# A depthwise convolution on VectorE alone, and the heads' norm of a gated linear recurrence in four steps

### What is the reference?

```python
for l in range(2):                                # D_MODEL 1024, 8 heads of 128, 256 prompt + 8 sample tokens
    h = rmsnorm(x, norm1_g[l]) * (1 + sc1) + sh1
    zq, zf, zi, zg, za, zb, gate_a, gate_b = split(h @ w_in[l])
    o, s_out = gla_chunked(q, k, v, logf, s_hgrn[l])          # gated linear recurrence
    o = o * lax.rsqrt(jnp.mean(o * o, axis=-1, keepdims=True) + EPS)      # the heads' norm
    o = o.reshape(B, T, HG_V) * hg_norm_g[l] * silu(zg)
    y_a = o @ w_hg_out[l]
    u = za * sigmoid(zb)
    v, buf = causal_depthwise_conv(u, s_conv[l], conv_w[l], conv_b[l])    # 31 taps, 1024 channels
    v = silu(layernorm(v, conv_ln_g[l], conv_ln_b[l]))
    y_b = v @ w_conv_out[l]
    mixed = sigmoid(gate_a) * y_a + sigmoid(gate_b) * y_b
    x = x + g1 * (mixed @ w_o[l])
    h2 = rmsnorm(x, norm2_g[l]) * (1 + sc2) + sh2
    x = x + g2 * (swiglu(h2) if l == 0 else moe_swiglu(h2))   # 8 experts in layer 1
return rmsnorm(x, final_norm_g), new states
```

### Which lines change?

The convolution's tiles 6 and 7 go from POOL to VectorE, and POOL keeps only the copies and products for the samples. The four quarters of the sample states start one projection earlier, and between them the norm of the prompt's heads is done two heads at a time; the samples' norm follows as a chain of its own. A list says how many taps VectorE draws after each projection.

```diff
-    STAGES[31 + 2 * _u] = STAGES.get(31 + 2 * _u, []) + [("kv", _u)]
-    STAGES[33 + 2 * _u] = [("os", _u)]
-    STAGES[min(34 + 2 * _u, 39)] = STAGES.get(min(34 + 2 * _u, 39), []) + [("ot", _u)]
+    STAGES[30 + 2 * _u] = STAGES.get(30 + 2 * _u, []) + [("kv", _u)]
+    STAGES[31 + 2 * _u] = STAGES.get(31 + 2 * _u, []) + [("hn", _u)]
+    STAGES[32 + 2 * _u] = [("os", _u)]
+    STAGES[min(33 + 2 * _u, 38)] = STAGES.get(min(33 + 2 * _u, 38), []) + [("ot", _u)]
+STAGES[38].append(("hs",))
+CONV_STEPS = [0] * 16 + [6] * 7 + [4, 3, 4] + [8] * 12 + [3, 10]
...
-POOL_CONV = (6, 7)
-DVE_CONV = tuple(t for t in range(KT) if t not in POOL_CONV)
+DVE_CONV = tuple(range(KT))
...
@@ TensorE
+            def heads_sum(l, b):
+                pe.wait_ge(s_osq, 5 * l + b + 1)
+                ps = open_use(("hn", l, b, 0))
+                mm(ps[:, :], ones[:, :], ROOTS[b % 2].rearrange("p a n -> p (a n)")).then_inc(psum_full, 1)
+
+            def samples_sum(l):
+                pe.wait_ge(s_osq, 5 * l + 5)
+                ps = open_use(("hs", l, 0))
+                mm(ps[:, 0:HEADS * TS], ones[:, :], SROOTS.rearrange("p k b -> p (k b)")).then_inc(psum_full, 1)
...
-                pe.wait_ge(s_osq, l + 1)
-                for hd in range(HEADS):
-                    ps = open_use(("hn", l, hd))
-                    mm(ps[:, 0:T], ones[:, :], as_kt(X1)[:, hd, :]).then_inc(psum_full, 1)
@@ ScalarE
+            def heads_square(l, b):
+
+                act.activation(ROOTS[b % 2], V[:, 2 * b:2 * b + 2, 0:TP], ACT.Square).then_inc(s_osq, 1)
+
+            def heads_roots(l, b):
+                if b < 3:
+                    if b > 0:
+                        act.wait_ge(s_hv, 4 * l + b)
+                    heads_square(l, b + 1)
+                name = ("hn", l, b, 0)
+                ps = await_use(act, name)
+                view = ROOTS[b % 2].rearrange("p a n -> p (a n)")
+                freed(act.activation(view, ps[:, :], ACT.Ln, bias=eps_col[:, 0:1], scale=1.0 / P), name)
+                own_read(name)
+                act.activation(view, view, ACT.Exp, scale=-0.5).then_inc(s_hn, 1)
+
+            def samples_roots(l):
+                own_read(("ot", l, 3, 0))
+                act.activation(SROOTS, V[:, :, TP:T], ACT.Square).then_inc(s_osq, 1)
...
-                own_read(("ot", l, 3, 0))
-                act.activation(as_kt(X1), V, ACT.Square).then_inc(s_osq, 1)
-                for hd in range(HEADS):
-                    log_mean(("hn", l, hd), as_kt(X0)[:, hd, :], 1.0 / P)
-                act.activation(X0, X0, ACT.Exp, scale=-0.5).then_inc(s_hn, 1)
@@ POOL
-                for j in range(CW):
-                    win = ubuf[:, tiles, j:j + TP]
-                    tap = cw[:, tiles, j:j + 1].broadcast_to(shape)
-                    if j == 0:
...
-                    else:
-                        pool.wait_ge(s_pconv, taps[0])
-                        link(pool.tensor_tensor(prod, win, tap, ALU.mult))
-                        pool.tensor_tensor(acc, acc, prod, ALU.add).then_inc(s_pconv, 1)
-                    taps[0] += 1
-                    if j == SAMPLE_TAP:
-                        sample_operands()
@@ VectorE
+                def heads_scaled(b, l=l):
+                    dve.wait_ge(s_hn, 5 * l + b + 1)
+                    rows = V[:, 2 * b:2 * b + 2, 0:TP]
+                    link(dve.tensor_tensor(rows, rows, ROOTS[b % 2], ALU.mult))
+                    dve.sem_inc(s_hv, 1)
+                    for hd in (2 * b, 2 * b + 1):
+                        dve.scalar_tensor_tensor(V[:, hd, 0:TP], V[:, hd, 0:TP], par_of("hgn", l)[:, hd:hd + 1], SG[:, hd, 0:TP],
+                                                 ALU.mult, ALU.mult)
+
+                def samples_scaled(l=l):
+                    dve.wait_ge(s_hn, 5 * l + 5)
+                    rows = V[:, :, TP:T]
+                    link(dve.tensor_tensor(rows, rows, SROOTS, ALU.mult))
+                    link(dve.tensor_tensor(rows, rows, bc(par_of("hgn", l), 2, [P, HEADS, TS]), ALU.mult))
+                    dve.tensor_tensor(rows, rows, SG[:, :, TP:T], ALU.mult).then_inc(s_on, 1)
...
-                    if r >= 2 * KT:
-                        for _ in range(3 if r < 24 else 6):
-                            next(conv, None)
+                    for _ in range(CONV_STEPS[r]):
+                        next(conv, None)
 
                 dve.wait_ge(s_sgr, l + 1)
-                for _ in range(20):
-                    next(conv, None)
-                dve.wait_ge(s_hn, l + 1)
-                link(dve.tensor_tensor(V, V, as_kt(X0), ALU.mult))
-                for hd in range(HEADS):
-                    ins = dve.scalar_tensor_tensor(V[:, hd, :], V[:, hd, :], par_of("hgn", l)[:, hd:hd + 1], SG[:, hd, :],
-                                                   ALU.mult, ALU.mult)
-                ins.then_inc(s_on, 1)
                 for t in range(KT):
...
                     if t == MU_AFTER:
                         for _ in conv:
                             pass
-                        dve.wait_ge(s_pconv, (l + 1) * CW)
                         done(s_cv)
-                    for _ in range(9):
+                    for _ in range(8):
                         next(conv, None)
```

More of the change, by code:

```diff
@@ L54 @@
 for _u in range(4):
-    STAGES[31 + 2 * _u] = STAGES.get(31 + 2 * _u, []) + [("kv", _u)]
-    STAGES[33 + 2 * _u] = [("os", _u)]
-    STAGES[min(34 + 2 * _u, 39)] = STAGES.get(min(34 + 2 * _u, 39), []) + [("ot", _u)]
+    STAGES[30 + 2 * _u] = STAGES.get(30 + 2 * _u, []) + [("kv", _u)]
[4 more added lines that the diff above has]
+CONV_STEPS = [0] * 16 + [6] * 7 + [4, 3, 4] + [8] * 12 + [3, 10]
 MOD_STAGE = {(0, 1): (0, 1), (0, 3): (0, 2), (1, 1): (1, 2)}
-STAGE_BANKS = {"att": 4, "vt": 4, "kt": 4, "s0": 2, "o": 4, "s1": 2, "kvs": 1, "kv": 4, "os": 1, "ot": 1}
+STAGE_BANKS = {"att": 4, "vt": 4, "kt": 4, "s0": 2, "o": 4, "s1": 2, "kvs": 1, "kv": 4, "os": 1, "ot": 1, "hn": 1, "hs": 1}
 MU_AFTER, VAR_AFTER = 3, 5
@@ L64 @@
 TT = [(0, P), (P, P), (TP, TS)]
-POOL_CONV = (6, 7)
-SAMPLE_TAP = 26
-DVE_CONV = tuple(t for t in range(KT) if t not in POOL_CONV)
+DVE_CONV = tuple(range(KT))
 _at = 0
@@ L97, in psum_order @@
                     mod(*MOD_STAGE[l, stage[1]])
-        out += [("hn", l, h) for h in range(HEADS)]
         for t in range(KT):
@@ L239, in trunk_kernel @@
         QZ = X1[:, 0:2048]
+        ROOTS = [X0[:, (6 + 4 * n) * P:(10 + 4 * n) * P].rearrange("p (a n) -> p a n", a=2) for n in range(2)]
+        SROOTS = X0[:, 14 * P:14 * P + HEADS * TS].rearrange("p (k b) -> p k b", b=TS)
         SNEW = F.rearrange("p k t -> p (k t)")[:, 0:KT * TS * PAST]
@@ L308, in trunk_kernel @@
         s_hn = sem("heads_roots_ready")
+        s_hv = sem("heads_scaled")
         s_on = sem("gated_heads_ready")
         s_conv = sem("conv_tap")
-        s_pconv = sem("pool_conv_tap")
         s_cs = sem("sample_products_ready")
@@ L643, in _ @@
                       "s1": lambda l: chunk_states("s1", l, 1), "kvs": sample_kv, "kv": sample_outer, "os": sample_out,
-                      "ot": sample_rows}
+                      "ot": sample_rows, "hn": heads_sum, "hs": samples_sum}
             pe.wait_ge(s_ct, 1)
@@ L945, in heads_out @@
                 load_state(l, 1)
+            def heads_square(l, b):
[14 more added lines that the diff above has]
+                act.activation(SROOTS, V[:, :, TP:T], ACT.Square).then_inc(s_osq, 1)
+                name = ("hs", l, 0)
+                ps = await_use(act, name)
+                view = SROOTS.rearrange("p k b -> p (k b)")
+                freed(act.activation(view, ps[:, 0:HEADS * TS], ACT.Ln, bias=eps_col[:, 0:1], scale=1.0 / P), name)
+                own_read(name)
+                act.activation(view, view, ACT.Exp, scale=-0.5).then_inc(s_hn, 1)
             def sample_kv(l):
@@ L953, in sample_kv @@
                 load_state(l, 2)
+                own_read(("o", l, 3))
+                heads_square(l, 0)
             def next_state(l, u):
@@ L980, in _ @@
             stages = {"att": levels, "vt": values, "kt": keys, "s0": first_state, "o": heads_out,
-                      "s1": lambda l: None, "kvs": sample_kv, "kv": next_state, "os": sample_out, "ot": sample_rows}
+                      "s1": lambda l: None, "kvs": sample_kv, "kv": next_state, "os": sample_out, "ot": sample_rows,
+                      "hn": heads_roots, "hs": samples_roots}
             act.wait_ge(s_c, 16)
@@ L1031, in _ @@
                         ps = await_use(act, name)
-                        if name == ("gb", l, POOL_CONV[0]):
-                            act.wait_ge(s_pconv, (l + 1) * CW)
                         freed(act.activation(dst[:, t, :], ps[:, 0:T], func), name)
@@ L1200, in _ @@
             pool.memset(ubuf[:, 0, 0:1], 0.0).then_inc(s_const, 1)
-            taps = [0]
             for l in range(LAYERS):
@@ L1221, in _ @@
                                    bc(cw[:, :, 0:PAST], 2, [P, KT, TS, PAST]), ALU.mult).then_inc(s_cs, 1)
```

(34 more changed lines are left out.)

### What does the profiler show before the change?

The page is one execution under the profiler, slowest core; times in us unless marked ns, Lnnn a source line. Parts: engine busy times, 40 slices in busy tenths (PEclk is TensorE's granted clock), DMA queues, the critical chain, the costliest instruction groups (busy, mean ns, idle before and its releaser), DMA issues.

```text
span 2059.7 us, 27915 instructions
## 1 busy us (share of the span) xinstructions
PE 1876.4 (91%) x10619; PEld 1595.1 (77%) x10619; DVE 1436.5 (70%) x1831; ACT 925.3 (45%) x920; POOL 216.5 (11%) x191
## 2 busy tenths in 40 slices
PE   4998969698999989996978879999999999999996
PEld 2986867485899969785856668888888888888885
DVE  3624799922665354379993259898989798988896
ACT  3521231221433145223122137676767676767674
POOL 2000594000000000049500000000000000000000
PEclk8999989799899989998989979999999999999998
DMA  8447516244655565641532229898989798989892
GB/s 334 147 161 319 186 54 250 82 142 154 235 184 172 176 245 184 245 145 61 216 122 94 111 93 349 333 365 316 367 322 358 309 367 321 367 319 368 319 368 112
DMA packets 66773, 482.71 MB, mean 234 GB/s; under 512 B 7552, under 2 KB 7552, under 8 KB 8768
## 3 DMA queue, kind: packets, MB, share of 16 engines
q1 hardware_dynamic: 63360, 458.76, 59.5%
q10 hardware_dynamic: 2592, 17.83, 2.2%
q0 software_dynamic: 672, 4.18, 0.7%
HBM read 468.00 MB, written 12.73 MB: 233 GB/s over the span
## 4 chain that ended last, share of the span: by engine, by line
PE 78%; DVE 15%; DMA 3%; ACT 2%; issue 2%; DVEq 0%; SPq 0%; ACTq 0%
PE bank L446 77%; DVE big L1451 6%; DMA ring<-in_stream 3%; PE bank L787 1%; DVE big L1448 1%; DVE attb L1467 1%; DVE big L1511 1%; DVE tmp L1431 1%; DVE tmp L1418 0%; DVE attb L1511 0%; DVE tmp L1430 0%; ACT big L1058 0%; PE bank L549 0%; DVE ring_lo L1317 0%; DVE tmp L1417 0%
## 5 line engine op out<-in xcount | busy, mean ns | idle before, releaser
L1307 DVE TENSOR_TENSOR w_lo<-ring,w_hi 128x2048 fp32r<-128x2048 f32 x266 | 597.3, 2288 | 72.6 <-ACT w_hi L869 69.9
L869 ACT ACTIVATE w_hi<-ring 128x2048 fp32r<-128x2048 f32 x266 | 498.3, 1916 | 38.4 <-PE bank L446 38.3
L446 PE MATMUL bank<-h,ring 128*128 128x264 f32 x1280 | 296.6, 391 | 0.0
L446 PE MATMUL bank<-w_hi,tok_hi 128*128 128x512 f32 x704 | 281.4, 400 | 3.8 <-issue 2.7
L446 PEld LDWEIGHTS bank<-h,ring 128*128 128x128 f32 x1280 | 242.9, 192 | 47.0 <-issue 6.5
L446 PE MATMUL bank<-w_lo,tok_hi 128*128 128x512 f32 x704 | 276.4, 393 | 0.0
L446 PE MATMUL bank<-w_hi,tok_lo 128*128 128x512 f32 x704 | 275.7, 392 | 0.0
L446 PE MATMUL bank<-big_r 128*128 128x264 f32 x736 | 213.2, 290 | 17.5 <-DVE tmp_r L1359 11.5
L1451 DVE SCALAR_TENSOR_TENSOR big<-ubuf,par,big 128x256 f32<-128x256 f32 x360 | 223.5, 694 | 2.1 <-DVE scratch L1281 2.0
L446 PE MATMUL bank<-big_r,ring_lo 128*128 128x264 f32 x736 | 211.4, 287 | 0.0
L446 PE MATMUL bank<-tmp_r,big_r 128*128 128x264 f32 x560 | 161.0, 288 | 0.0
(11 more groups left out here) (267 smaller groups left out, 2619.8 us busy)
## 6 DMA issues: line engine op xcount, KB each, us to landing
ring<-in_moe SPq DMA_DIRECT2D x266, 1024.0 KB, 6.2
ring<-in_stream SPq DMA_DIRECT2D x169, 1024.0 KB, 5.0
big<-in_state_h ACTq DMA_DIRECT2D x4, 1024.0 KB, 6.0
out_hs<-big ACTq DMA_DIRECT2D x4, 1024.0 KB, 3.9
attb<-in_state_h ACTq DMA_DIRECT2D x2, 1024.0 KB, 4.8
qkv<-in_state_h ACTq DMA_DIRECT2D x2, 1024.0 KB, 7.3
out_hs<-attb ACTq DMA_DIRECT2D x2, 1024.0 KB, 5.9
out_hs<-qkv ACTq DMA_DIRECT2D x2, 1024.0 KB, 3.9
```

What stands on the lines that cost most here:

```text
L446: return nc.tensor.matmul(out, lhsT, rhs, start=start, stop=stop)
L869: act.activation(w_hi[:, n % SPLIT_RING, :], ring[:, at % RING, :], ACT.Copy).then_inc(m_hi, 1)
L1307: dve.tensor_tensor(w_lo[:, n % SPLIT_RING, :], ring[:, at % RING, :], w_hi[:, n % SPLIT_RING, :].bitcast(fp32), ALU.subtract).then_inc(m_ ...
```

### How long did it take before?

| | before |
|---|---|
| time, median of 3 runs | 2061.6 us (2060.26 to 2063.56) |
| profiled execution: time / span | 2061.47 / 2059.7 us |
| PE busy | 1876.4 us (91%) |
| DVE (VectorE) busy | 1436.5 us (70%), 1831 instructions |
| ACT (ScalarE) busy | 925.3 us (45%) |
| POOL (GpSimd) busy | 216.5 us (11%), 191 instructions |
| mean granted TensorE clock | 0.953 of full speed |
| DVE taps, line 1451, 128 x 256 | x360, 223.5 us, 694 ns each on average |
| chain that ended last | PE 78%, DVE 15%, DMA 3% |

### What was predicted before the run?

VectorE was taken to bound the levels and the sample-stage pairs. Following its order, layer 0's convolution ends at 399 to 404 us instead of 411, 7 to 12 us a layer, 15 to 23 in two: 2044 us, range 2029 to 2058.

### Faster or slower?

| | before | after |
|---|---|---|
| time, median of 4 runs each | 2060.93 us (2057.83 to 2063.56) | 2042.66 us (2040.43 to 2045.25) |
| span of the profiled execution | 2059.7 us | 2040.7 us |
| DVE taps, 128 x 256 | x360, 694 ns each, 223.5 us | x480, 492 ns each, 199.5 us |
| POOL busy | 216.5 us | 44.8 us |
| VectorE busy | 1436.5 us | 1394.5 us |

A forecast was written before the change was run, and what follows sets the result against it.

The forecast's parts named there:

- The taps' cost before: Convolution on VectorE: 248 taps alone cost 99 us, against about 129 for the 186 of before at 694 ns each.
- The levels: Through the attention levels VectorE gains some 20 us, of which TensorE can take back its wait: 13 to 16 us.
- The pairs of sample stages: In four pairs VectorE needs 12.4 us each where TensorE needs some 10; VectorE bounds, about 10 us lost.
- The norm off the path: End of the mixer: the prompt's norm leaves the path, a samples' chain of some 4 us remains; 13 us won.
- the lead: At the mean: an unsized amount to be taken off the 17 us lost back there.
- VectorE's own order: Layer 0's convolution ends at 399 to 404 us instead of 411: 7 to 12 us a layer, 15 to 23 in two.
- The wait for the mean: Before the mean 86 taps are left instead of 66; TensorE waits some 25 us instead of 8, 17 lost back.
- The rival: Norm steps wait for ScalarE's table loads and roots, VectorE idles some 4 us in four pairs: 2067 us; slower given 0.08.

### Why was the prediction right, and which of its steps missed?

The forecast was 2044 us, with a range of 2029 to 2058; the time is 2042.66.

**The main cause.** Two tiles of the convolution on POOL slowed down VectorE, the engine that bounded the stage, by more than the work they took from it. With the convolution taken off POOL, and the norm and the sample states left as they were, the ratio to before was 0.9914 (0.989 to 0.9939), against 0.9909 for the whole change. With the change complete and POOL kept busy for nothing, the kernel took 2128.95 us. A tap (one of 31 per tile, 128 x 256) took VectorE 1.30 us beside POOL and 0.40 alone. In the page's busy time the 360 taps with an addition took 223.5 us and the 480 of after take 199.5, 12 us a layer less for a third more work. In layer 0's stage, from the last GLU tile to the last tap, all of VectorE's busy time fell from 180.5 to 159.4 us, 21.1 us; 10.6 of them became idle time (4.3 us before, 14.9 after, of which 4.27 and 8.56 in two pieces), and 10.5 us made the stage shorter, 184.8 to 174.2. In layer 1 it went from 185.5 to 174.3.

**The taps' cost before: a term that was mis-sized.** The step was: 248 taps alone are 99 us a layer, against about 129 for the 186 of before, 186 times the mean record of 694 ns. Records of neighbouring instructions overlap, so the mean record is too long a price. By busy time 180 of the 186 took 111.8 us (223.5/2) and the other six, the first taps of their tiles, 6.9, together 118.7. After the change 240 taps took 99.8 us (199.5/2), 0.42 each, but the eight first ones took 9.3, because six of them (8.59 us) ran beside POOL's copies and product for the samples. So the taps by themselves went from 118.7 to 109.1 us, 10 us a layer and not 30. Most of the rest of the 21.1 us came from VectorE's other two-input operations beside POOL: the eleven of the levels and the decayed keys took 27.5 us before and 15.5 after.

The Trainium skill ("SBUF — State Buffer", section "SBUF: two separate sides") gives a mechanism: VectorE and GpSimd share one pair of ports to SBUF, as an exclusive lock held for a whole instruction, and an operation of VectorE with two SBUF inputs needs it while GpSimd's operation reads SBUF. The traces agree. POOL and VectorE in the kernel before:

```profile
230.48 4.23 POOL L1220 TENSOR_TENSOR sconv<-sconv,par 128x1920 f32<-128x1920 f32 x1
230.84 4.95 DVE L1418 TENSOR_TENSOR tmp<-big 128x1024 f32<-128x1024 f32 x1
...
268.21 1.10 POOL L1249 TENSOR_TENSOR big<-ubuf,par 128x512 f32<-128x512 f32 x1
268.34 7.84 DVE L1451 SCALAR_TENSOR_TENSOR big<-ubuf,par,big 128x256 f32<-128x256 f32 x6
269.39 1.33 POOL L1250 TENSOR_TENSOR big<-big 128x512 f32<-128x512 f32 x1
270.80 1.10 POOL L1249 TENSOR_TENSOR big<-ubuf,par 128x512 f32<-128x512 f32 x1
```

POOL's timeline has a multiplication of 1.10 us and an addition of 1.33 in a cycle of 2.59 us, and VectorE gets two taps into each cycle, one per instruction of POOL: 1.30 us apiece. Where POOL's useless work had a cycle of 2.50 us, a tap took 1.25. The one operation of 128x1024 that met POOL's product of 4.23 us took 4.95 us instead of the 1.2 that it takes alone, and ended 1.1 us behind that product.

**The levels.** The step was: VectorE bounds the levels of attention, and TensorE takes back 13 to 16 us. From VectorE's marker behind the convolution's last input tile to the transposes of the decayed keys it was 70.5 us before (226.11 to 296.56) and 51.5 after (227.69 to 279.15): 19.0 us, so the step was right in kind and 3 us too small at its upper end. The wait for the keys went from 12.9 to 0.7 us, and a wait of 3.6 us for a level's operand went too. The other 3.2 us are in TensorE's own work, which took 50.7 us of busy time for 53.9 while the granted clock in this stretch rose from 0.89 to 1.00.

**The pairs of sample stages.** They were put at 12.4 us a pair, VectorE-bound, from 16 taps, the state's update and the norm's part; a pair measured 12.4 us. What that costs TensorE was put at about 10 us and was too large: its waits for VectorE's marker in the pairs were 0.3, 1.9 and 1.9 us, 4.2 in all.

**The norm off the path: the step that failed.** It was booked as "13 us won", with 17 us lost again at the mean as a separate item, less the lead. These are largely one and the same thing seen twice: VectorE had filled the time of TensorE's wait with 20 taps, and with the norm moved ahead these stood in front of the mean. With the norm's part alone the kernel took 2063.03 us beside 2062.76 (ratio 0.9991 to 1.0015): no gain was measured, since TensorE's 9.7 us wait for the gated heads came back as a wait for the mean of 20.3 instead of 8.1 us.

**Two accounts of one stage.** The prediction's account of TensorE's gains and losses, 13 to 16 won, 10 lost, 13 won and 17 lost, gives -1 to 2 us a layer and a lead without a price, which is not the forecast, and where its terms can be measured they missed: 19.0 us won in the levels, 4.2 lost in the pairs, 20.4 lost at the mean. The forecast came from following VectorE's own order, by which the convolution ends at 399 to 404 us; it ended at 401.9. That reckoning sees only VectorE, and VectorE was what counted. (Twice its 7 to 12 us is 14 to 24 and not 15 to 23; the forecast lies in either.)

**The wait for the mean** was put at 25 us after the change; it was 28.5. Before the change it was 8.1 us; the 8.7 of the prediction's first paragraph is the total of two waits.

**The rival**, VectorE idle for some 4 us in each pair while it waits for ScalarE's table loads and roots, did not happen: the four steps of the norm started with no wait for ScalarE, as VectorE was behind ScalarE by then. After the change one wait of VectorE for ScalarE is left in the stage, 4.27 us ahead of the decayed keys.

### What carries over to other kernels?

Before work is given to an idle engine, look at what the busy engine's own operations cost beside it: here POOL took a quarter of the convolution, and in return made VectorE's remaining taps cost up to three times as much. Where one engine is busy through a whole stage, reckon the stage in that engine's order alone; here moving another engine's wait earlier won nothing, and the two waits must not be entered in the sum as a gain and a loss of their own. What does help is work moved into the bounding engine's last idle gap: with 21 taps of each layer moved from just ahead of the mean into VectorE's gap of 8.6 us, the changed kernel took 2023.08 us instead of 2042.66, as much again as the change itself had won.

### What did the runs show of the hardware?

- Not every operation of VectorE suffers beside POOL. Taps (SBUF in, SBUF out) went from 0.40 to 1.25 and 1.30 us, and two-input operations of 128x1024 from 1.2 us to between 1.8 and 2.3, but copies under a mask out of a PSUM bank took 2.55 to 2.59 us for four with and without POOL's work.
- The state update, which adds a PSUM bank, took 4.21 us for sixteen in the kernel before while POOL was still in its taps (330.01 us; POOL's last addition starts at 338.65) and also behind them (352.10 us).
- An operation doesn't need two tensors as inputs to suffer: the first tap of a tile, one tensor times a scalar, took 0.37 us apiece once POOL was silent (0.74/2) and 1.16 us apiece beside POOL's taps in the kernel before (3.47 us for three, at 242.25 us).
- The TensorE clock followed the gaps: granted 1.00, the level of 2.4 GHz, from 226 to 297 us after the change (0.89 before), where TensorE worked without a gap. While it waited for the mean it fell to 0.50, the level of 1.2 GHz (381 to 400 us, no matmul), was 0.51 from 400 to 406 us, when TensorE started again, and 1.00 from 406 to 412.
